# Eight-core encoder layer: order and grain of the first loads, and of the work that first reads them

## The diff under test

Before, the loads were prm, dt's weights, half of tile 0, half of x's chunk 0, the other half of tile 0, the other half of x, tile 1 in two halves. Now they are tile 0, prm, x's chunk 0 in its two halves, dt's weights, tile 1; a tile is one load. ScalarE and VectorE still split a tile in two pieces of 512 columns, but each piece waits for the whole tile, and both of tile 0's come before any of x. B0's chunk 0 runs as one group of eight k, and dt's product for chunk 0 comes behind it. VectorE scales dt's weights after x's chunk 0 in place of before.

```diff
@@ SyncE
-        eng.dma_start(prm[:], params).then_inc(prm_in, 16)
-        eng.dma_start(wdt_raw[:], w_dt).then_inc(wdt_in, 16)
-        load_half(0, 0)
-        load_x(0, 0)
-        load_half(0, 1)
-        load_x(0, 1)
-        load_half(1, 0)
-        load_half(1, 1)
+        load_w(0)
+        eng.dma_start(prm[:], params).then_inc(prm_in, 16)
+        load_x(0, 0)
+        load_x(0, 1)
+        eng.dma_start(wdt_raw[:], w_dt).then_inc(wdt_in, 16)
+        load_w(1)
@@ ScalarE
-            eng.wait_ge(w_in[t] if h else first_in[t], 16)
+            eng.wait_ge(*loaded(t))
...
         head_half(0, 0)
+        head_half(0, 1)
         eng.wait_ge(prm_in, 16)
-        head_in(0, range(4))
-        head_half(0, 1)
-        head_in(0, range(4, KD))
+        head_in(0)
         head_half(1, 0)
         head_half(1, 1)
@@ TensorE
-        for half in (range(KD // 2), range(KD // 2, KD)):
-            dt_chunk(0, half)
-            long_chunk(B0, 0, half)
+        long_chunk(B0, 0)
+        dt_chunk(0)
         long_chunk(B1, 0)
@@ VectorE
-        eng.wait_ge(prm_in, 16)
...
+        for h in range(2):
+            rest_half(0, h)
+        eng.wait_ge(prm_in, 16)
+        rest_in(0)
         eng.wait_ge(wdt_in, 16)
         after()
         eng.tensor_tensor(wdt[:, :, 0:HEADS], wdt_raw[:], prm_col("pre_g", 0, KD).unsqueeze(2).broadcast_to([P, KD, HEADS]),
                           ALU.mult).then_inc(wdt_ready, 1)
-        for h in range(2):
-            rest_half(0, h)
-            rest_in(0, range(4 * h, 4 * h + 4))
         for h in range(2):
             rest_half(1, h)
```

More of the change, by code:

```diff
@@ L200, in hybrid_mixer_kernel @@
     more_in = [sem(f"more_in{j}") for j in range(len(MORE))]
-    first_in = [sem(f"first_in{t}") for t in range(2)]
     first_hi, first_lo = map(sem, ("first_hi", "first_lo"))
@@ L305, in load_x @@
             eng.dma_start(x_in[c][:, ks, :], x_chunks[c][:, ks, :]).then_inc(x_half_in[2 * c + h], 16)
-        def load_half(t, h):
-            cols = slice(HALF * h, HALF * (h + 1))
-            eng.dma_start(w_raw[:, t, cols], w_tiles[t, :, cols]).then_inc(w_in[t] if h else first_in[t], 16)
+        load_w(0)
         eng.dma_start(prm[:], params).then_inc(prm_in, 16)
+        load_x(0, 0)
+        load_x(0, 1)
         eng.dma_start(wdt_raw[:], w_dt).then_inc(wdt_in, 16)
-        load_half(0, 0)
-        load_x(0, 0)
-        load_half(0, 1)
-        load_x(0, 1)
-        load_half(1, 0)
-        load_half(1, 1)
+        load_w(1)
         for c in (1, 2):
```

## What the kernel has to compute

```python
h = rmsnorm(concat([meta, x]), pre_g)              # 1040 tokens x 1024
proj = einsum('bld,dn->bln', h, w_in)              # one input projection
# parts of proj: short gated convolution (a_*), Mamba-2 SSD (b_z, b_x, b_bm, b_cm, b_dt), Conformer (c_*)
xs, bs, cs = split(silu(causal_dwconv(concat([b_x, b_bm, b_cm]), ssm_conv_w, ssm_conv_b)))
y_b = rmsnorm(ssd_scan(xs, bs, cs, b_dt, ...) * silu(b_z), ssm_norm_g)
m = einsum('blm,md->bld', concat([y_a, y_b, y_c]), w_out)
return (h_in + rmsnorm(m, post_g))[:, N_META:]
```

## The kernel as it stood

| | before |
|---|---|
| median of 3 runs (lowest to highest) | 267.74 us (267.57 to 268.05) |
| the profiled execution | 267.46 us, span of its slowest core 265.7 us |
| spans of the cores | 264.5 to 265.7 us |
| TensorE busy | 253.8 us, 96% |
| VectorE / ScalarE / GpSimd busy | 220.8 / 134.7 / 22.3 us |
| DMA traffic | 39.87 MB, mean 150 GB/s |

### Profiler output for the unedited kernel

One profiled execution on the slowest core, in us unless ns is written; L12 is line 12 of the kernel. 1 busy time (PEld: TensorE's weight loads), 2 busy tenths in 40 slices (PEclk: granted clock), 3 DMA queues, 4 the chain that ended last, 5 costly groups with the idle time before them and its releaser, 6 DMA issues.

```text
span 265.7 us, 4378 instructions; the slowest of 8 cores (264.5 to 265.7 us)
## 1 busy us (share of the span) xinstructions
PE 253.8 (96%) x1685; PEld 234.6 (88%) x1685; DVE 220.8 (83%) x449; ACT 134.7 (51%) x200; POOL 22.3 (8%) x30
## 2 busy tenths in 40 slices
PE   6599899999999999999999999999999999999991
PEld 6479688999999999999999988998997998887881
DVE  1597976998899977898598899979987849989983
ACT  2696462772697540301213345144386267678943
POOL 3034340000000000000000000000000000012603
PEclk9799999999999999999999999999999999999997
DMA  5999623305520571254067048038115507999932
GB/s 79 327 332 329 240 84 100 137 2 158 168 71 1 158 185 54 52 190 158 0 176 221 1 114 247 36 88 263 47 33 164 200 5 173 297 306 323 297 108 79
DMA packets 11508, 39.87 MB, mean 150 GB/s; under 512 B 1248, under 2 KB 1504, under 8 KB 11488
## 3 DMA queue, kind: packets, MB, share of 16 engines
q1 hardware_dynamic: 11488, 39.60, 48.7%
HBM read 39.07 MB, written 0.52 MB: 149 GB/s over the span
## 4 chain that ended last, share of the span: by engine, by line
PE 75%; DVE 16%; DMA 3%; ACT 3%; issue 1%; SPq 1%; DVEq 0%
PE ps L714 13%; PE ps L686 12%; PE ps L685 11%; PE ps L684 11%; PE ps L880 5%; DVE w_lo L1043 4%; PE ps L728 4%; PE ps L729 3%; PE ps L730 3%; DVE h_lo L1051 3%; DMA x_in<-x_chunk 3%; PE ps L866 3%; DVE x_in L1061 2%; ACT x_in L442 2%; DVE x_in L1058 2%
## 5 line engine op out<-in xcount | busy, mean ns | idle before, releaser
L684 PE MATMUL ps<-h_hi,w_hi 128*128 128x346 f32 (+4 forms) x240 | 80.3, 334 | 0.1
L686 PE MATMUL ps<-h_hi,w_lo 128*128 128x346 f32 (+4 forms) x240 | 77.7, 324 | 0.0
L685 PE MATMUL ps<-h_lo,w_hi 128*128 128x346 f32 (+4 forms) x240 | 77.6, 324 | 0.0
L1043 DVE TENSOR_TENSOR w_lo<-w_raw,w_hi 128x1024 fp32r<-128x1024 f32 x42 | 50.8, 1231 | 4.3 <-ACT w_hi L425 4.3
L684 PEld LDWEIGHTS ps<-h_hi,w_hi 128*128 128x128 f32 x240 | 45.7, 191 | 1.9 <-issue 1.2
L685 PEld LDWEIGHTS ps<-h_lo,w_hi 128*128 128x128 f32 x240 | 45.8, 191 | 0.3
L686 PEld LDWEIGHTS ps<-h_hi,w_lo 128*128 128x128 f32 x240 | 45.7, 190 | 0.4
L425 ACT ACTIVATE w_hi<-w_raw 128x1024 fp32r<-128x1024 f32 x42 | 41.9, 1046 | 0.2 <-DMA w_raw<-w_tiles 0.2
L499 ACT ACTIVATE xs<-xr,prm 128x694 f32<-128x694 f32 (+1 forms) x16 | 13.1, 820 | 54.4 <-DVE xr L1083 54.4
L714 PE MATMUL ps<-h_own,w_raw 128*128 128x130 f32 (+2 forms) x288 | 37.3, 285 | 0.0
L714 PEld LDWEIGHTS ps<-h_own,w_raw 128*128 128x128 f32 x288 | 35.8, 190 | 0.0
(11 more groups left out here) (180 smaller groups left out, 350.2 us busy)
## 6 DMA issues: line engine op xcount, KB each, us to landing
w_raw<-w_tiles SPq DMA_DIRECT2D x60, 512.0 KB, 5.0
x_in<-x_chunk SPq DMA_DIRECT2D x2, 940.0 KB, 14.2
x_in<-x_chunk SPq DMA_DIRECT2D x2, 684.0 KB, 9.9
w_raw<-w_tiles SPq DMA_DIRECT2D x4, 256.0 KB, 8.1
more_raw<-w_tiles SPq DMA_DIRECT2D x2, 512.0 KB, 7.9
x_in<-x_chunk SPq DMA_DIRECT2D x2, 456.0 KB, 8.0
pg<-post_g SPq DMA_DIRECT2D x1, 512.0 KB, 8.6
x_tm<-x_own SPq DMA_DIRECT2D x1, 512.0 KB, 9.5
```

The source lines that it names most:

```text
L684: mm(dst, hi, h_hi[:, k, a:a + w], start=(k == 0), stop=False)
L685: mm(dst, hi, h_lo[:, k, a:a + w], start=False, stop=False)
L686: last = mm(dst, lo, h_hi[:, k, a:a + w], start=False, stop=(k == KD - 1))
L1043: eng.tensor_tensor(halves("lo", s), halves("raw", s), halves("hi", s).bitcast(F32), ALU.subtract).then_inc(wlo_dve, 1)
```

## A guess before measuring

The prediction took the chain of waits over x's landing, ScalarE and VectorE up to 42 us as the bound, not TensorE; the first sum 0.6 us earlier, off 267.74 us, gave about 267.1 us, range 265.7 to 268.3 us.

## On the chip

The edit cost 0.53% of the run time.

| | before | changed |
|---|---|---|
| median (lowest to highest), 4 runs each | 267.65 us (267.41 to 268.05) | 269.12 us (268.87 to 269.38) |
| ratio to before, 95% interval | | 1.0053 [1.0040, 1.0065] |
| profiled execution; span of its slowest core | 267.46; 265.7 us | 269.02; 267.3 us |
| spans of the eight cores | 264.5 to 265.7 us | 265.2 to 267.3 us |

What follows compares the result with a forecast made beforehand.

Steps and rivals of the forecast that it cites:

- That VectorE's chain from the first sum on sets the time: Up to 42 us: VectorE's chain from its sum of squares (17.04 us) sets the steady stream's start at 41.96 us.
- The landing of x 1 us earlier: Loads at the front: x's second half lands near 10.8 us instead of 11.77 us; first half stays near 9.5 us.
- That the squares would wait for dt's product behind B0: Chunk 0: dt's product stands behind all of B0 and squaring waits for it, until about 14.9 us instead of 14.36 us.
- 16 of them take 3.4 us, eight more at full clock 0.9 us, dt 0.6 us: about 14.9 us: TensorE, chunk 0: B0's 24 matmuls from near 10 us, 16 at the slow clock, then dt's product, ending about 14.9 us.
- 1.5 us for ScalarE's squares: After dt's product at 14.9 us: squares end near 16.2 us, VectorE adds at 16.4 us instead of 17.04 us.
- such a loss, on the sums: GpSimd's squares fall on VectorE's sums and may cost some of the 0.6 us gain; no size given.
- The rival that was named for a slower time: Low load rate belongs to the first microseconds: x lands 0.5 us later, time 268.3 us; slower by over 0.2%: 0.20.

## Looking back

### Why the prediction was wrong: dt's product came at the end of 5 us of slow matmuls

267.1 us was predicted, within 265.7 to 268.3 us; 269.12 us was measured, 1.47 us slower than before where 0.6 us faster was forecast.

**The main cause.** dt's product for chunk 0 was moved behind all 24 matmuls of B0. It is the last reader of x's chunk 0, and ScalarE's and GpSimd's squares overwrite x in place, so VectorE's chain waits for it. That chain sets when the steady stream starts. In the changed kernel VectorE's first sum of squares came at 18.30 us instead of 17.04 us. The kernel before with this one move took 269.85 us, 2.2 us more; the changed kernel with dt's product put back to the middle of B0 took 267.51 us, as before.

**That VectorE's chain from the first sum on sets the time: right.** The sum started 1.26 us later, the statistics of chunk 2 1.27 us later.

**The landing of x 1 us earlier: right in direction, too small.** The second half was forecast near 10.8 us in place of 11.77 us and was there by about 10.1 us. The first half was left at 9.5 us, since all of tile 0 went ahead of it; it landed at 8.3 us. The slices of 5 to 44 GB/s between 2.8 and 4.8 us were gone, and tile 0 was there at 5.4 us in place of 8.2 us for its first half. It bought nothing, because ScalarE and VectorE then waited 3.05 us and 2.19 us for dt's product.

**That the squares would wait for dt's product behind B0: foreseen.** Its size was not.

**The failed step: "16 of them take 3.4 us, eight more at full clock 0.9 us, dt 0.6 us: about 14.9 us".** This put the end of dt's product at 14.9 us; on the slowest core it came at 16.35 us, 1.45 us later. B0 started 0.45 us earlier than forecast (9.55 us), so the two prices were short by more than that:

- All 24 matmuls ran 0.21 us apart, from 9.55 us to 14.98 us: 5.43 us, not 4.3 us. The forecast gave the slow clock to 16 of them, which fits the one core of before that was read, where matmuls were quick again from 13 us.
- dt's product took 1.37 us, not 0.6 us. Even at full clock that price was too low: 0.6 us is what half of the product, eight instructions, had taken before, and all 16 take 0.98 us on a core whose clock was back. The second half in the kernel before, on the core that was read:

```profile
13.34 0.59 PE L769 MATMUL ps<-x_in,wdt 128*32 128x228 f32 x8
```

The whole product in the changed kernel, core 3:

```profile
13.44 0.98 PE L760 MATMUL ps<-x_in,wdt 128*32 128x228 f32 x16
```

Behind that came 1.95 us to the sum at 18.30 us, where the forecast had allowed 1.5 us for ScalarE's squares. What ended last was VectorE's own copy and dt_join, three small adds of constants: from the copy to the sum 1.92 us passed, and 1.02 us before. The chain of the kernel before has there:

```profile
16.02 0.30 DVE dt_cm L1115
16.32 0.28 DVE dt_join L1138
```

The first add of dt_join took 0.71 us in the chain of the changed kernel, and 0.28 us before. It now ran beside GpSimd's squares (from 16.50 us), which dt's product had released at the same moment; before, these ran from 14.12 to 16.55 us, mostly beside VectorE's rest of tile 1. The forecast named such a loss, on the sums, and gave it no price. That the two engines hold each other up is argued from these times and wasn't tested apart. As dt_join reads only the constant `ident`, VectorE could have done it in the 2.19 us in which it idled; by an estimate that gives up to 0.5 us, as ScalarE's squares ended at 17.79 us (16.44 + 1.35), and no run tried it. Together: 1.13 + 0.77 + 0.45 - 0.45 = 1.90 us, the way from the 16.40 us forecast for the first sum to the measured 18.30 us.

**The slow clock was in the trace before, hidden.** Core 3 of the kernel before, windows:

```profile
8.00:10.00 2.00, 0.99 (x8) 0.24 (x9) 0.79 (x3) 1.10 (x3) 0.00 (x0) 0.62 1.01 313
10.00:12.00 2.00, 1.98 (x9) 2.00 (x10) 1.94 (x5) 2.00 (x6) 0.00 (x0) 0.50 1.00 338
12.00:14.00 2.00, 2.00 (x14) 1.08 (x13) 2.00 (x6) 1.75 (x5) 0.00 (x1) 0.50 1.01 361
14.00:16.00 2.00, 2.00 (x13) 2.00 (x14) 1.93 (x5) 2.00 (x3) 1.92 (x2) 0.68 1.02 316
```

It was slow until about 15 us, longer than on the slowest core of that execution (about 13 us), and still its first sum started at 16.09 us and its span was 265.2 us. dt's second half ran at 12.83 us, ahead of half of B0, so what the clock stretched behind it was work that the squares did not wait for. The change put that stretch on the chain. With 17 warm-up calls in place of 10 the changed kernel took 266.82 to 267.16 us in the four executions of ten in which no core was slowed, and up to 269.33 us in the others; the kernel before took 267.53 us with them, as without. So the loss needs both, the late dt product and the slow clock, and either taken away takes it back.

**The rival that was named for a slower time** (x lands later, 268.3 us) was not what happened: x landed earlier. It had dt's product end at 15.5 us or later, as it did, but for another reason.

**Left open:** what the loads alone are worth. The comparisons put 0.1 us (dt in the middle) to 0.7 us on them, and none separates them from the order of the splits. Also open is which of the moved loads had caused the slices of 5 to 44 GB/s.

### What to carry to other kernels

Before moving an operation behind a longer one "since there is time", ask who waits for its last read: here a product of 1.0 us at full clock released an in-place overwrite on which another engine's chain hung. Price the matmuls ahead of it at the slow clock for their whole length, on every core, and read the slowest core's chain, since one slowed core of eight sets the time. Small late readers belong as early as their inputs allow; an earlier load gains only up to the next thing waited for.

### What the runs showed of the hardware

- How long the clock stays low differed by core within one execution of one kernel. In the changed kernel it rose near 12.2 us on core 6 and near 15.8 us on core 5, though both had idled from 6.0 us, the end of the warm-up, to B0's first matmul (9.02 and 9.55 us). The Trainium skill, "TensorE: Matmul & The Clock Gate", Part 1, says that the throttled state is the default and activity releases it; the traces agree on the release, with 0.50 behind the idle stretch and 1.00 once TensorE had been busy, and they show how uneven it is between cores. That the default is the throttled state the column doesn't show: it reads 1.00 before the first matmul.
- The column of the granted clock can miss a slow stretch: core 2 of the changed kernel shows 1.00 from 8 to 16 us, but its matmuls of 228 columns last 0.42 us each until past 13 us, as at 0.50 elsewhere (0.27 us at 1.00). The durations are the surer sign.
- VectorE's operations stretch beside GpSimd's. In the kernel before, the rest of tile 1's second half took 1.44 us beside GpSimd's squares of x (14.12 to 16.5 us), and 0.69 us elsewhere. The Trainium skill, "SBUF — State Buffer", section "SBUF: two separate sides", has the two engines share a port pair under an exclusive lock, which fits: the longer one lasted 0.75 us more, and GpSimd's first squares ran on 0.9 us beside it. No run here took GpSimd's squares away.
